# Triangular inverses of the delta rule: diagonal 16x16 blocks solved together on VectorE, then three merges on TensorE, in place of seven doubling levels

### What does this kernel compute?

```python
def gated_deltanet(q, k, v, z, a, b, conv_w, a_log, dt_bias, norm_gain):
    q, k, v = jnp.split(silu(causal_dwconv(concat(q, k, v), conv_w)), 3, axis=-1)
    q = l2n(heads(q)) * (B_DIM ** -0.5); k = l2n(heads(k)); v = heads(v)     # 4 heads of 128
    ...
    G = jnp.cumsum(g, axis=-1)
    decay = jnp.exp(jnp.where(tril, G[..., :, None] - G[..., None, :], -jnp.inf))
    Lmat = jnp.where(strict, jnp.einsum('bhnid,bhnjd->bhnij', kb, k) * decay, 0.0)
    T = lax.linalg.triangular_solve(eye + Lmat, eye, left_side=True, lower=True, unit_diagonal=True)
    u = T @ (v * beta[..., None])
    w = T @ (kb * jnp.exp(G)[..., None])
    ...
    def step(state, xs):                    # one chunk after the other
        v_new = u_c - w_c @ state
        o = qd_c @ state + a_c @ v_new
        state = state * gl_c + kd_c.T @ v_new
```

### What was edited?

The inverse of the 16x16 diagonal blocks no longer comes from doubling levels. `low_sp` writes the 8 diagonal blocks of 4 chunks and 4 heads to a table in DRAM and reads them back so that each of the 128 partitions holds one block of 16x16. `low_dve` solves all of them at once in 15 rows of two operations. `inv_sp` carries the results back by DRAM into the diagonal of `invT`, which GpSimd has zeroed. There are two such batches. Three merges (16 to 32, 32 to 64, 64 to 128) follow for each pair in seven steps. GpSimd's masks are gone, and the spreading of the gates moves from ScalarE to GpSimd. The masks `upper` of all eight chunks are built and both batches are solved ahead of the pair loop. The projection of z stands before those of k and v, four of the 32 bisection cuts go into the first pair, and the selection of keys into the third. The two loads of the output weights come behind the moves. The rest of the diff (buffers, counts of semaphores, small waits) follows from this.

```diff
@@ -35,7 +35,10 @@
 ATT_SCALE = A_LAT ** -0.5
 IDX_SCALE = IDX_DIM ** -0.5 * IDX_HEADS ** -0.5
 SLOPES = [2.0 ** (-8.0 * (h + 1) / A_HEADS) for h in range(A_HEADS)]
-LEVELS = 7
+BASE = 16
+BASES = P // BASE
+BATCH = 4
+NBATCH = NT // BATCH
 OWN = NT - 1
 O0 = OWN * P
 HIST = CONV_W - 1
@@ -75,8 +78,8 @@
     add("first", [[(0, w_first)]])
     add("aq", whole(w_in, AQ, 2 * HALF))
     add("q", whole(w_in, BQ, HALF))
+    add("z", whole(w_in, BZ, HALF))
     add("kv", whole(w_in, BK, 2 * HALF))
-    add("z", whole(w_in, BZ, HALF))
     add("out", whole(w_out, 0, D))
     add("query", whole(w_query, 0, 4 * HALF))
     return segs, first
@@ -850,24 +856,24 @@
 
 
 
+        STEPS = 7
         RECUR = [[(0, "ks")], [(0, "vn")], [(0, "ds")], [(1, "ks")], [(1, "vn")], [(1, "ds")], []]
-        PREPARE = [[(-1, "b")], [(0, "a")], [(0, "u"), (1, "s")], [(0, "b")], [(1, "a")], [(1, "u"), (2, "s")], []]
-        PREPARE_FIRST = [[], [(-2, "b")], [(-1, "b"), (0, "a")], [(0, "u"), (1, "s")], [(0, "b")], [(1, "a"), (1, "u")],
-                         [(2, "s")]]
+        PREPARE = [[], [0], [], [], [1], [], []]
         PAIRS = NT // 2
 
 
-        def delta_pairs(pre, level_x, rec):
-
+        def delta_pairs(pre, step_x, rec):
+
+            for c in range(2):
+                pre(c, "b")
             for p in range(PAIRS):
-                for l in range(LEVELS):
-                    level_x(p, l)
-                    for x, piece in RECUR[l] if p else ():
+                for i in range(STEPS):
+                    step_x(p, i)
+                    for x, piece in RECUR[i] if p else ():
                         rec(2 * p - 2 + x, piece)
-                    for x, piece in PREPARE[l] if p else PREPARE_FIRST[l]:
+                    for x in PREPARE[i]:
                         if 2 * p + 2 + x < NT:
-                            pre(2 * p + 2 + x, piece)
-                level_x(p, LEVELS)
+                            pre(2 * p + 2 + x, "b")
 
 
         TAIL = [("rec", OWN - 1, "ks"), ("q", 0), ("rec", OWN - 1, "vn"), ("s", 0), ("rec", OWN - 1, "ds"), ("rows", 0),
@@ -969,39 +965,58 @@
...
+
+        def low_dve(dve, step, k):
+
+            dve.wait_ge(low_moved, LOW_MOVED * (k + 1))
+            dve.wait_ge(low_eye, k + 1)
+            for q in range(1, BASE):
+                step(dve.scalar_tensor_tensor(out=low_part[:, 0:q, 0:q], in0=low_inv[:, 0:q, 0:q], scalar=-1.0,
+                                              in1=low[:, 0:q, q].unsqueeze(1).broadcast_to([P, q, q]), op0=ALU.mult,
+                                              op1=ALU.mult))
+                ins = dve.tensor_reduce(low_inv[:, 0:q, q], low_part[:, 0:q, 0:q], AX.X, ALU.add)
+                if q < BASE - 1:
+                    step(ins)
+                else:
+                    ins.then_inc(low_done, 1)
 
         def delta_dve(dve, step):
             def pre(c, piece):
                 pre_dve(dve, step, c, piece)
 
-            def level_x(p, l):
-                if (p, l) == (0, 2):
-
-                    dve.wait_ge(l2_mm, H4 + 1)
-                    step(dve.memset(state, 0.0))
-                if p == 0 and LEVELS - SELECT_PARTS <= l < LEVELS:
-                    selected_dve(dve, step, l - LEVELS + SELECT_PARTS)
+            def step_x(p, i):
+                if p == 2 and 1 <= i <= SELECT_PARTS:
+                    selected_dve(dve, step, i - 1)
                 for x in range(2):
                     c = 2 * p + x
-                    if l == 0:
-                        dve.wait_ge(d_inv0, c + 1)
-                        if p:
-
-                            dve.wait_ge(d_tr, n_large(p - 1, LEVELS, x))
-                        dve.transpose(inv[x], invT[c % 4]).then_inc(d_invx, 1)
-                    elif l < LEVELS:
-                        dve.wait_ge(d_dx, n_step(p, l, x))
-                        dve.wait_ge(d_invx, n_mask(p, l - 1, x))
-                        dve.tensor_tensor(even_cols(inv[x], l), even_cols(inv[x], l),
-                                          packed(bank(2 * x)[:, HP // 2:HP], l), ALU.subtract).then_inc(d_invx, 1)
-                        if l < SMALL_L:
-                            dve.wait_ge(d_invx, n_mask(p, l, x))
-                            dve.transpose(invT[c % 4], inv[x]).then_inc(d_invt, 1)
+                    if i == 0:
+
+                        dve.wait_ge(inv_moved, INV_MOVED * (c // BATCH + 1))
+                        dve.transpose(inv[x], invT[:, c, :]).then_inc(d_invx, 1)
+                    elif i == 1:
+                        dve.wait_ge(d_dx, n_merge(p, 0, x))
+                        for at in range(0, P, 2 * BASE):
+                            ins = dve.tensor_scalar(blocks(invT[:, c, :], at, BASE, at + BASE),
+                                                    blocks(bank(2 * x + 1), at, BASE, at + BASE), -1.0, None, ALU.mult)
+                        ins.then_inc(d_invt, 1)
+                        dve.wait_ge(d_invt, n_two(p, 0, x))
+                        dve.transpose(inv[x], invT[:, c, :]).then_inc(d_invx, 1)
+                    elif i == 3:
+                        dve.wait_ge(d_dx, n_merge(p, 1, x))
+                        for at in range(0, P, 4 * BASE):
+                            ins = dve.tensor_scalar(blocks(invT[:, c, :], at, 2 * BASE, at + 2 * BASE),
+                                                    blocks(bank(2 * x + 1), at, 2 * BASE, at + 2 * BASE), -1.0, None,
+                                                    ALU.mult)
+                        ins.then_inc(d_invt, 1)
+                    elif i == 6:
+                        dve.wait_ge(d_dx, n_merge(p, 2, x))
+                        dve.tensor_scalar(blocks(invT[:, c, :], 0, HALF_P, HALF_P), top(bank(2 * x))[0:HALF_P, :, :], -1.0,
+                                          None, ALU.mult).then_inc(d_inv, 1)
 
             def rec(c, piece):
...
@@ -1139,39 +1149,66 @@
                     act.wait_ge(d_yt, 1)
                     act.activation(mixT[:, H4:2 * H4, :], heads(bank(5)), ACT.Copy).then_inc(d_mix, 1)
 
-            delta_pairs(pre, level_x, rec)
+            delta_pairs(pre, step_x, rec)
             return rec
 
-        def delta_pool(pool):
-            for p in range(PAIRS):
-                for l in range(LEVELS):
-                    for x in range(2):
-                        c, n = 2 * p + x, n_mask(p, l, x)
-                        masked = upper_s[x][(LEVELS * p + l) % 2]
-                        if l == 0:
-                            pool.wait_ge(d_upper, c + 1)
-                        if n == 1:
-
-                            pool.wait_ge(proj_mm, N_KV)
-                        if n == 3:
-
-                            pool.wait_ge(proj_out, NJOBS)
-
-                        if l == 2:
-                            pool.wait_ge(d_inv0, c + 1)
-                        elif l > 2:
-                            pool.wait_ge(d_n1, n_step(p, l - 2, x))
-                        elif p:
-                            pool.wait_ge(d_n1, n_step(p - 1, LEVELS - 2 + l, x))
-                        pool.tensor_tensor(heads(masked), heads(upper[c % 4]), all_heads(level[:, l, :]),
-                                           ALU.mult).then_inc(d_us, 1)
-                        if l == 0:
-
-                            pool.wait_ge(d_us, n)
-                            if c >= 4:
-                                pool.wait_ge(d_vn, c - 3)
-                            pool.tensor_tensor(heads(invT[c % 4]), all_heads(ident[:, :]), heads(masked),
-                                               ALU.subtract).then_inc(d_inv0, 1)
+        def spread_pool(pool, c):
+
+            if c == 0:
+                pool.wait_ge(l2_done, 1)
+            else:
+                pool.wait_ge(d_pre, 3 * c - 1)
+            pool.tensor_copy(heads(spread[:, 0, :]), per_head(gate(G_G, c))).then_inc(d_spread, 1)
+            pool.tensor_copy(heads(spread[:, 1, :]), per_head(gate(G_BRK, c))).then_inc(d_spread, 1)
+
+        def low_pool(pool, step, k):
+
+            if k == 0:
+                pool.wait_ge(row_sum, UNITS)
+            else:
+                pool.wait_ge(inv_moved, INV_MOVED * (k - 1) + INV_OUT)
+            step(pool.memset(low_inv, 0.0))
+            pool.affine_select(out=low_inv, in_=low_inv, compare_op=ALU.not_equal, fill=1.0, base=0,
+                               pattern=[[1, BASE], [-1, BASE]], channel_multiplier=0).then_inc(low_eye, 1)
+
+        def delta_pool(pool, step):
+            for c in range(NT):
+                spread_pool(pool, c)
+                if c == BATCH - 1:
+                    low_pool(pool, step, 0)
+            pool.wait_ge(proj_mm, NJOBS)
+            for k in range(NBATCH):
+                pool.memset(invT[:, BATCH * k:BATCH * (k + 1), :], 0.0).then_inc(inv_zero, 1)
+            low_pool(pool, step, 1)
+
+        def low_sp(sp, k):
+
+            sp.wait_ge(d_upper, BATCH * (k + 1))
+            if k == 0:
+                sp.wait_ge(row_sum, UNITS)
+            else:
```

(145 more changed lines are left out.)

145 lines of the change are left out of this document (59 added, 86 removed).

### What does the profiler show before the change?

One profiled execution on the slowest core, in us unless ns is written; L12 is line 12 of the kernel. 1 busy time (PEld: TensorE's weight loads), 2 busy tenths in 40 slices (PEclk: granted clock), 3 DMA queues, 4 the chain that ended last, 5 costly groups with the idle time before them and its releaser, 6 DMA issues.

```text
span 903.0 us, 9232 instructions; the slowest of 8 cores (895.9 to 903.0 us)
## 1 busy us (share of the span) xinstructions
PE 723.7 (80%) x3114; PEld 458.9 (51%) x3114; DVE 502.9 (56%) x1122; ACT 328.7 (36%) x740; POOL 256.1 (28%) x278
## 2 busy tenths in 40 slices
PE   2689999999899999999999677485866557486677
PEld 1585645454598999887759433132322222132222
DVE  1554788774457556644327474746547473744434
ACT  4324788588634443134331312120312112121111
POOL 5002011110535465410003234152433424153320
PEclk9699999999868999699999789898897969799888
DMA  8986645830500000003186999999999999999995
GB/s 257 332 253 218 210 140 187 241 132 1 186 1 24 1 1 2 1 1 94 47 201 199 332 333 333 331 334 337 335 335 326 333 335 336 334 338 334 331 327 195
DMA packets 41056, 193.80 MB, mean 215 GB/s; under 512 B 5105, under 2 KB 5361, under 8 KB 23601
## 3 DMA queue, kind: packets, MB, share of 16 engines
q0 software_dynamic: 23408, 151.27, 50.4%
q1 hardware_dynamic: 17602, 41.94, 15.3%
HBM read 192.67 MB, written 0.52 MB: 214 GB/s over the span
## 4 chain that ended last, share of the span: by engine, by line
PE 52%; DMA 26%; DVE 11%; ACT 6%; issue 3%; POOL 1%; SPq 0%; POOLq 0%; DVEq 0%; ACTq 0%
DMA arena<-uv_tab,idx 21%; PE pair L1969 12%; PE pair L1729 10%; PE pair L1249 5%; PE pair L1228 5%; PE pair L1683 3%; DMA arena<-uv_tab,half_idx 3%; PE pair L549 3%; DMA arena<-x 2%; PE pair L1551 2%; PE pair L1504 1%; PE pair L1469 1%; ACT own_rows L822 1%; PE pair L1280 1%; PE pair L758 1%
## 5 line engine op out<-in xcount | busy, mean ns | idle before, releaser
L1729 PE MATMUL pair<-arena,diag 128*128 128x512 f32 x512 | 264.8, 674 | 127.0 <-ACT diag L1759 126.7
L1729 PEld LDWEIGHTS pair<-arena,diag 128*128 128x128 f32 x512 | 107.0, 216 | 284.2 <-ACT diag L1759 164.8
L1838 DVE CUSTOM_DVE_ANT_0 arena<-arena 128x1024 f32<-128x1024 f32 x128 | 155.8, 1223 | 163.2 <-DMA arena<-uv_tab,idx 162.9
L1653 POOL DMA_INDIRECT arena<-uv_tab,idx x126 | 135.5, 1075 | 341.0 <-PE pair L1729 226.3
L1969 PE MATMUL pair<-arena 128*128 128x512 f32 (+1 forms) x368 | 140.0, 539 | 0.0
L1759 ACT ACTIVATE diag<-ident,act 128x128 f32<-128x128 f32 x128 | 45.4, 395 | 202.2 <-DVE act L1825 194.4
L1166 POOL TENSOR_TENSOR arena<-arena,level 128x512 f32<-128x512 f32 x56 | 71.1, 1293 | 110.3 <-PE pair L1228 56.0
L1969 PEld LDWEIGHTS pair<-arena 128*128 128x128 f32 x368 | 64.2, 190 | 68.7 <-issue 68.7
L1228 PE MATMUL pair<-arena 128*128 128x64 f32 x384 | 53.6, 296 | 7.9 <-POOL arena L1166 4.1
L1228 PEld LDWEIGHTS pair<-arena 128*128 128x128 f32 x384 | 52.1, 215 | 9.6 <-issue 5.0
L1249 PE MATMUL pair<-arena 128*128 128x64 f32 x384 | 55.1, 304 | 0.0
(11 more groups left out here) (299 smaller groups left out, 895.0 us busy)
## 6 DMA issues: line engine op xcount, KB each, us to landing
arena<-w_rows POOLq DMA_DIRECT2D x32, 512.0 KB, 5.1
arena<-w_in SPq DMA_DIRECT2D x6, 2048.0 KB, 12.0
arena<-w_mod SPq DMA_DIRECT2D x8, 1024.0 KB, 32.0
arena<-w_query SPq DMA_DIRECT2D x4, 2048.0 KB, 11.2
arena<-x SPq DMA_DIRECT2D x2, 2048.0 KB, 13.4
arena<-w_out SPq DMA_DIRECT2D x2, 2048.0 KB, 8.4
arena<-uv_tab,idx POOLq DMA_INDIRECT x126, 26.1
own_rows<-w_first SPq DMA_DIRECT2D x1, 1840.0 KB, 27.1
```

The source lines that it names most:

```text
L1653: pool.indirect_dma_start(out=ring[j % RING], out_offset=None, in_=uv_tab[:, :], in_offset=row).then_inc(row_in[j % RING], 16)
L1729: ins = pe.matmul(bank(hf), diag[j % 4][:, :], uv[:, D + hf * HALF:D + (hf + 1) * HALF], start=(j == 0), stop=(j == NJ - 1))
L1838: dve.tensor_tensor_reduce(out=junk[j % 2], in0=uv[:, 0:D], in1=h2, scale=1.0, scalar=0.0, op0=ALU.mult, op1=ALU.add, accum_out=dots[:, j: ...
```

### How long did it take before?

| | |
|---|---|
| time, median of 3 runs | 905.08 us (904.61 to 906.31) |
| the profiled execution: its time, and the span of its slowest core | 904.73 us, 903.0 us |
| busy share of that span | TensorE 80%, VectorE 56%, ScalarE 36%, GpSimd 28% |
| granted TensorE clock, mean by core | 0.907 to 0.918 |
| spans of the cores | 895.9 to 903.0 us |
| chain that ended last | TensorE 52%, DMA 26%, VectorE 11%, ScalarE 6% |

### Faster or slower?

Slower: a run takes 2.9% more time than it did.

The changed kernel is slower. Against runs of the kernel before it took 1.0288 times as long (95% interval 1.024 to 1.0335), some 26 us of 905.08. The median of its five runs is 937.19 us, the fastest 925.68 us, which is also the profiled one (span 923.9 us on core 5, against 903.0 us before). Some of the five had one die at a lower clock; the ratio leaves those out.

A forecast was written before the change was run, and what follows sets the result against it. It took TensorE and the chain crossing it, 161 us of merges, to bound the kernel. First merge at 293 plus 97 us of pairs gave 390 against 401, 11 to 12 us gained: 893 us, range 876 to 914.

The forecast's parts named there:

- The sum: First score matmul of the attention: first merge at 293 us plus 97 us of pairs gives 390 against 401.
- a shift of the attention's start reaches the kernel's end nearly whole: Attention, search and gather hang on the end of the 161 us merge stretch, so its shift should reach the kernel's end.
- The size of the new work: Ahead of the pair loop: a solve of 30 dependent small operations 8 us; masks of chunks 5 to 7 until 274.
- The moves by DRAM: Each batch crosses DRAM twice in 64-byte pieces, 2048 a way: 8 to 10 us, bounded by 16.
- The way to the other side: Moves at full bound, cold TensorE making pairs 27 us: start 307, end 415, kernel 918 us; slower given 0.26.
- z before kv is taken as neutral: Projections: putting z ahead of k and v was taken to cost or gain nothing.
- The first merge near 293 us: Start of the pair loop: masks, solves, move and load put the first merge there, 53 us later than before.
- Four pairs in 97 us, only the first at the lower clock: Pair loop: a pair falls from 40 us to about 23; four, the first at half clock, take about 97 us.
- The four VectorE products in 1.4 us in place of 4.76: Before the last chunk: with GpSimd's masks gone, four VectorE products fall from 4.76 to about 1.4 us.

### Why was the prediction wrong?

The kernel was forecast at 893 us, 12 us faster; it is 2.9% slower. The main cause is the order in which the new work stands, not its amount. TensorE's mask products for chunk 1 were put where they wait 4.94 us for VectorE in the middle of the projections, and the second batch's move and solve stand ahead of the first merge, though the first two pairs don't need them. With the masks one projection job later the ratio fell from 1.0288 to 1.0108; with the second solve then spread over the first two pairs it fell to 0.9897. The two together are the whole loss and 9 us more.

The sum went wrong in two terms. The first score matmul was forecast at 390 us and came at 424.0. Of these 34 us, 18.6 were there at the first merge (311.6 in place of 293), and 15.4 came in the pair loop (112.4 in place of 97). The second batch's place ahead of the loop was in the sum and paid as priced; the masks' place in the projections was not in it.

Point by point:

- **That a shift of the attention's start reaches the kernel's end nearly whole** held for the change: first score matmul 22.7 us later, span 20.9 us longer.
- **The size of the new work** was about right. A solve takes 9.1 us (268.04 to 277.2), against 8 estimated; the estimate took 0.34 us for an operation on 256 elements, which is the part of it on the chain, and the whole operation took 0.42 us. The masks of chunks 5 to 7 took 14.3 us (277.1 to 291.4), against 13. The busy time of the one product fell from 53.6 to 25.1 us.
- **The moves by DRAM** were put at 8 to 10 us a way, with 16 as the bound. The second batch's move took 5.0 us from the first of its eight issues to the last landing (291.47 to 296.46), and the load behind it 1.94 us. The term was sized too high: the 0.126 us a packet that it came from was an average over packets of 2.4 KB (41.94 MB in 17602), and these carry 64 bytes. In the Trainium skill, "DMA: Bandwidth & Descriptors", section "Anatomy of one DMA — SWDGE (gpsimd) path", a transfer that GpSimd issues has a fixed cost of about 2 us, mostly the receipt from the target memory. These transfers are issued by SyncE, and the trace shows about the same for them: 1.7 us from issue to landing for 16 KB in 64-byte pieces out of SBUF, 2.0 us for 128 KB back.
- **The way to the other side** that was named was a late start (307 us, by moves at their full bound) with pairs of 27 us on a cold TensorE, and a kernel of 918 us. The moves did not reach their bound; the start came even later, for another reason. The pairs did take 28.1 us each on the slowest core, but also 26.8 on the cores with the higher clock (107.1 to 107.5 us for four), so the clock is only a part of their length.
- **"z before kv is taken as neutral"** held for z itself: with z early and the masks moved back, the last projection matmul is at 235.6 to 239.3 us, against 235.6 to 241.4 before. The step that failed stands beside it unsaid: the mask products of two more chunks inside the projections were taken as free. They put the last projection at 247.0 to 253.4 us, and everything after it later.
- **The first merge near 293 us** came at 311.6. The last projection matmul of the profiled core started at 253.4 us, against 235.6 on that of the kernel before, and these 17.8 us are nearly all of the 18.6 missed; from there to the first merge took 58.2 us, against 57.4 in the sum. That this stretch fits so well is in part luck: behind the masks the sum has some 11 us for the move and the load, which took 7, and nothing for the 4.1 us from the end of the second solve (307.5) to the merge. With the masks one job later the last projection is back at 235.6 to 239.3 us, and the first merge still comes at 298.0 to 301.8: the stretch then takes 62 us, with the mask products of one more chunk in it.
- **Four pairs in 97 us, only the first at the lower clock**, took 112.4 us. Two terms were missed. The clock stayed at 0.68 in the middle of the loop on the slowest core, with TensorE busy 24.82 of 30 us. And side work counted for nothing is on the chain: the four last bisection cuts, which the change itself moved from the projections into the first pair, and the five parts of the key selection, which it moved from the first pair into the third. The pair that carries the selection took 35.7 us, the next one 25.1. With both moved ahead of the second solve, and the masks later, the loop was 94.9 to 100.8 us, which is what the prediction had said of it, for a kernel that had been arranged otherwise.
- **The four VectorE products in 1.4 us in place of 4.76** held: 1.06 us on the chain, with GpSimd idle beside them.

Of the slow clock: that TensorE runs slowly because it idles in the set-up was the natural reading. In the Trainium skill, "TensorE: Matmul & The Clock Gate", section "HAM oscillation — how this bites in real kernels", waits between short bursts make the clock fall again, so that each burst starts at the lower level. The set-up agrees: short bursts of mask products, granted clock 0.56 to 0.62 on the eight cores. The loop does not follow from it. With 106 products on constants added to the set-up the clock rose there to 0.77 to 0.79 on the six cores that had fallen in the projections, and stayed at 0.67 to 0.71 in the middle of their loops; the kernel took 1.0276 times as long as the one before the change.

What went with the loop's clock was the clock in the projections before it. In each of the four kernels that keep the wait (the changed one, and those with the solves left out, with the set-up filled, and with only the side work moved), every core with 0.82 to 0.85 behind it had a longer loop than every core with 1.00 (in the changed kernel 112.3 to 113.7 us against 107.1 to 107.5). Taking away the wait put all eight cores at 1.00 in that stretch, and their loops between 102.3 and 107.4 us. Why a core that has fallen in the projections runs its loop slowly is open. It is not the only way to a slow loop either: with the second solve in the loop two cores had loops of 114.3 and 111.9 us behind projections at 1.00.

The range was too narrow for a further reason. The loop has several lengths, by the clock that each core gets, and the slowest of eight cores counts: 107.1 to 113.7 us in one execution (TensorE busy 87.7 of 107.1 us on one core, 95.3 of 112.3 on another), against 156.9 to 161.0 us for the longer loop before.

### What carries over to other kernels?

- When work is taken off the engine that bounds a loop, ask what else stands in it. Here four bisection cuts, moved into the loop by the change, and the key selection cost 1.2% once the merges took half the time; both were better placed ahead of the second solve, where VectorE waits 7 us for the move anyway.
- A batched step saves work and adds a barrier. Put ahead of the loop only what its first turn needs; the second batch's solve alone cost 2.1% by standing in front of two pairs that didn't use it.
- Before moving a dependent product between independent matmuls on an in-order engine, see what the other engine has queued ahead of its input. One job's distance, with the last of four such products behind the projections, was worth 1.8%.

### What did the runs show of the hardware?

- TensorE can be busy without a break and still not be at its upper clock. Core 5 of the changed kernel had 25.00 of 25.00 us busy at 0.84 from 225 to 250 us, in the same execution in which core 3 had 1.00 at 23.98 of 25 us.
- Such a difference comes and goes. In the changed kernel it was gone behind the loop (1.00 on all eight cores from 440 to 480 us). With the second solve in the loop it came there: cores 1 and 4 had 0.87 in the loop and reached the first score matmul at 390.3 and 390.5 us, but ended at spans of 880.8 and 897.0 us, a difference of 16 us that the loop doesn't show. By stretch, core 1 and then core 4:

```profile
420.00:460.00 40.00, 37.90 (x182) 23.54 (x181) 14.35 (x37) 14.51 (x32) 0.00 (x0) 1.00 0.37 133
```

```profile
420.00:460.00 40.00, 39.19 (x176) 26.39 (x175) 9.30 (x25) 10.16 (x23) 0.00 (x0) 0.81 0.27 79
```

- The cores at the lower clock come as neighbours. From 225 to 245 us they were cores 0, 1, 4 and 5 in the changed kernel, 2 and 3 with the solves left out, 0 to 3, 6 and 7 with the busy set-up, 2, 3, 6 and 7 with the selection ahead; the two of a pair differ by 0.01 or less. So it is hardly each core's own doing; what the two share, no run here shows.
- Half the columns don't make a product with a full stationary matrix much cheaper here. Before the change eight products of 64 columns took 1.73 us, 0.22 us each, and in the same loop a group of four of 128 columns took 0.95 us, 0.24 us each. So merging in fewer products of full width, as the change does, is the cheaper shape. From the chain of waits of before (a product shows as two records):

```profile
335.86 0.95 PE pair L1280 x8
336.81 1.73 PE pair L1228 x16
```
